# GpSimd's additions, remainders and kappa products given to VectorE and to DMAs, and masked copies set between conv products

## The edit

- The meta tokens: a DMA of the GpSimd queue copies 16 columns and a second one adds the others in place (accum_op), straight from memory; the sync queue's load and its tile go.
- x_lo of the FFN's normed input goes from GpSimd to VectorE (four low_pair).
- w_lo of tiles 3 and 6 of the second block goes to VectorE; VectorE's and ScalarE's order of the norm, the x split, the shifts and the scalings around tiles 2 to 5 is changed.
- The four products for kappa and beta go to VectorE as three (one forms -kk * a_gate, which two products then use); the two scalar_tensor_tensor for beta become plain products.
- GpSimd does conv product 0, then the masked copies and f_t of group 0, then conv products 1 to 3.
- TensorE waits for glu_ready behind the first group's turns in place of ahead of them.

```diff
@@ sync
-                if t == 8:
-                    sp.wait_ge(norm_part, 4)
-                    sp.dma_start(meta_sb, meta_t).then_inc(second_loaded, 16)
-                elif t == 14:
+                if t == 14:
                     sp.dma_start(second_sb, second).then_inc(second_loaded, 16)
@@ gpsimd
-            for q in range(4):
-                two = slice(2 * q, 2 * q + 2)
-                pool.wait_ge(high_part, 4 * X_NORM2 + q + 1)
-                pool.tensor_tensor(x_lo[:, two, 0:TX], sq[:, two, 0:TX], x_hi[:, two, 0:TX].bitcast(F32),
-                                   ALU.subtract).then_inc(x_split, 1)
-            pool.wait_ge(second_loaded, 32)
             pool.wait_ge(norm_part, 4)
-            pool.tensor_copy(hx[:, :, 0:N_META], meta_sb[:, :, 0:N_META]).then_inc(meta_added, 1)
-            pool.tensor_tensor(hx[:, :, N_META:FRAME], hx[:, :, N_META:FRAME], meta_sb[:, :, N_META:FRAME], ALU.add).then_inc(meta_added, 1)
-            pool_splits(B_IN2 + 1, N_TILES)
-            pool.wait_ge(cexp_ready, 2)
-            pool.wait_ge(shifted, F_V + 1)
-            pool.tensor_tensor(kappa, k_new, e_neg, ALU.mult).then_inc(kappa_ready, 1)
-            pool.wait_ge(kappa_ready, 1)
-            pool.tensor_tensor(e_neg, a_gate, e_neg, ALU.mult).then_inc(kappa_ready, 1)
-            pool.wait_ge(cexp_ready, 4)
-            pool.tensor_tensor(kappa_end, k_new, e_end, ALU.mult).then_inc(kappa_ready, 1)
-            pool.wait_ge(kappa_ready, 3)
-            pool.tensor_tensor(e_end, a_gate, e_end, ALU.mult).then_inc(kappa_ready, 1)
+            pool.dma_start(hx[:, :, 0:N_META], meta_t[:, :, 0:N_META]).then_inc(meta_added, 16)
+            pool.dma_start(hx[:, :, N_META:FRAME], meta_t[:, :, N_META:FRAME], accum_op=ALU.add).then_inc(meta_added, 16)
             pool.wait_ge(glu_ready, 1)
-            pool.wait_ge(second_loaded, 32)
-            for m in range(4):
+            pool.wait_ge(second_loaded, 16)
+            def conv_multiply(m):
                 if m >= 2:
                     pool.wait_ge(conv_summed, m - 1)
                 windows = bass.AP(tensor=glu.tensor, offset=glu[:, m, :].offset, ap=[list(glu[:, m, :].ap[0]), [1, TO], [1, TAPS]])
                 pool.tensor_tensor(conv_prod[:, m % 2], windows, ...
+            conv_multiply(0)
@@ gpsimd, behind the masked copies and f_t of group tg
+                if tg == 0:
+                    for m in range(1, 4):
+                        conv_multiply(m)
@@ tensor
-            pe.wait_ge(glu_ready, 1)
             pe.wait_ge(up_ready, 12)
             pe.wait_ge(feats_ready, 2)
...
             turn_in(0, range(16))
+            pe.wait_ge(glu_ready, 1)
             pe.wait_ge(kappa_ready, 4)
             grams(0, 0, "lt")
@@ vector
             split_low(dve, B_FFN + RAW_UP + 1)
+            for q in range(4):
+                low_pair(X_NORM2, q, TX)
             scale_raw(B_FFN + 2, 2, TX)
...
             def low(s):
-                split_low(dve, B_IN2 + s, slots=(0, 1))
+                split_low(dve, B_IN2 + s)
             low(2)
             norm_scale(4, T2, 3)
+            norm_pair(0, hx, T2, "mix2")
+            low(3)
+            norm_pair(1, hx, T2, "mix2")
+            low_pair(X_NORM4, 0, T2)
             scale_raw(B_IN2, 0, T2)
-            norm_pair(0, hx, T2, "mix2")
+            norm_pair(2, hx, T2, "mix2")
+            low_pair(X_NORM4, 1, T2)
+            norm_pair(3, hx, T2, "mix2")
+            low_pair(X_NORM4, 2, T2)
             shift(F_LOW, zl[:, 0, :], 12)
+            low_pair(X_NORM4, 3, T2)
             scale_raw(B_IN2 + 1, 1, T2)
-            norm_pair(1, hx, T2, "mix2")
+            low(4)
             shift(F_K, zk[:, 0, :], 4)
-            norm_pair(2, hx, T2, "mix2")
-            norm_pair(3, hx, T2, "mix2")
-            for q in range(4):
-                low_pair(X_NORM4, q, T2)
-            low(4)
             scale_raw(B_IN2 + 2, 2, T2)
+            low(5)
             shift(F_K + 1, zk[:, 1, :], 5)
-            low(5)
...
             shift(F_V + 2, zv[:, 2, :], 10)
+            dve.wait_ge(cexp_ready, 4)
+            dve.tensor_tensor(kappa_end, k_new, e_end, ALU.mult).then_inc(kappa_ready, 1)
+            dve.tensor_tensor(kappa, k_new, e_neg, ALU.mult).then_inc(kappa_ready, 1)
...
             dve.tensor_tensor(alpha, kk, e_prev, ALU.mult)
+            dve.wait_ge(kappa_ready, 2)
+            dve.scalar_tensor_tensor(out=k_new, in0=kk, scalar=-1.0, in1=a_gate, op0=ALU.mult, op1=ALU.mult).then_inc(kappa_ready, 1)
             shift(F_V + 3, zv[:, 3, :], 11)
-            dve.wait_ge(kappa_ready, 4)
-            dve.scalar_tensor_tensor(out=beta, in0=kk, scalar=-1.0, in1=e_neg, op0=ALU.mult, op1=ALU.mult)
-            dve.scalar_tensor_tensor(out=beta_end, in0=kk, scalar=-1.0, in1=e_end, op0=ALU.mult, op1=ALU.mult)
+            dve.wait_ge(kappa_ready, 3)
+            dve.tensor_tensor(beta_end, k_new, e_end, ALU.mult).then_inc(kappa_ready, 1)
+            dve.tensor_tensor(beta, k_new, e_neg, ALU.mult)
             dve.tensor_tensor(rho, z_r, e_cum, ALU.mult).then_inc(feats_ready, 1)
@@ scalar
-            act.wait_ge(raw_scaled, RAW4 + 1)
-            shift_copy(F_LOW, zl[:, 0, :], 12)
-            act.wait_ge(raw_scaled, RAW4 + 2)
-            shift_copy(F_K, zk[:, 0, :], 4)
             split_high(act, B_IN2 + 4)
             act.wait_ge(tiles_used, B_IN2 + 3)
             for q in range(4):
                 act.wait_ge(norm_part, 4 + q + 1)
                 act.activation(x_hi[:, 2 * q:2 * q + 2, :], sq[:, 2 * q:2 * q + 2, :], ACT.Copy).then_inc(high_part, 1)
+                if q == 1:
+                    act.wait_ge(raw_scaled, RAW4 + 1)
+                    shift_copy(F_LOW, zl[:, 0, :], 12)
+            act.wait_ge(raw_scaled, RAW4 + 2)
+            shift_copy(F_K, zk[:, 0, :], 4)
```

More of the change, by code:

```diff
@@ L223, in bass_transformer_pair @@
         masks_sb = room(N_MASKS)
-        meta_sb = carve(masks_at, KD, FRAME)
         cmp_at = at[0]
@@ L762, in _ @@
             pool.memset(zeros[:], 0.0).then_inc(pool_filled, 1)
[L763 to L767, removed]
-            for q in range(4):
-                two = slice(2 * q, 2 * q + 2)
-                pool.wait_ge(high_part, 4 * X_NORM2 + q + 1)
-                pool.tensor_tensor(x_lo[:, two, 0:TX], sq[:, two, 0:TX], x_hi[:, two, 0:TX].bitcast(F32),
-                                   ALU.subtract).then_inc(x_split, 1)
-            pool.wait_ge(second_loaded, 32)
-            pool.wait_ge(norm_part, 4)
-            pool.tensor_copy(hx[:, :, 0:N_META], meta_sb[:, :, 0:N_META]).then_inc(meta_added, 1)
-            pool.tensor_tensor(hx[:, :, N_META:FRAME], hx[:, :, N_META:FRAME], meta_sb[:, :, N_META:FRAME], ALU.add).then_inc(meta_added, 1)
-            pool_splits(B_IN2 + 1, N_TILES)
-            pool.wait_ge(cexp_ready, 2)
-            pool.wait_ge(shifted, F_V + 1)
-            pool.tensor_tensor(kappa, k_new, e_neg, ALU.mult).then_inc(kappa_ready, 1)
-            pool.wait_ge(kappa_ready, 1)
-            pool.tensor_tensor(e_neg, a_gate, e_neg, ALU.mult).then_inc(kappa_ready, 1)
-            pool.wait_ge(cexp_ready, 4)
-            pool.tensor_tensor(kappa_end, k_new, e_end, ALU.mult).then_inc(kappa_ready, 1)
-            pool.wait_ge(kappa_ready, 3)
-            pool.tensor_tensor(e_end, a_gate, e_end, ALU.mult).then_inc(kappa_ready, 1)
+            pool.wait_ge(norm_part, 4)
+            pool.dma_start(hx[:, :, 0:N_META], meta_t[:, :, 0:N_META]).then_inc(meta_added, 16)
+            pool.dma_start(hx[:, :, N_META:FRAME], meta_t[:, :, N_META:FRAME], accum_op=ALU.add).then_inc(meta_added, 16)
             pool.wait_ge(glu_ready, 1)
-            pool.wait_ge(second_loaded, 32)
-            for m in range(4):
+            pool.wait_ge(second_loaded, 16)
+            def conv_multiply(m):
                 if m >= 2:
@@ L1273, in low_rank @@
                 if n == 0:
-                    pe.wait_ge(second_loaded, 32)
+                    pe.wait_ge(second_loaded, 16)
                 pe.wait_ge(lowrank_ready, (1, 1, 2)[n])
@@ L2100, in _ @@
             dve.wait_ge(tiles_used, B_FFN + 3 * NF)
-            dve.wait_ge(meta_added, 2)
+            dve.wait_ge(meta_added, 32)
             norm_rows(3, "ffn_post", lambda q: low_raw(1, q, hx, "mix2"))
@@ L2711, in _ @@
             row_root_act(3)
-            act.wait_ge(meta_added, 2)
+            act.wait_ge(meta_added, 32)
             raw_act(1, hx, "mix2", lambda q: act.wait_ge(norm_out, 4 + q + 1))
```

## The computation

```python
def second_block(x, meta_tokens, g_mix, w_in, ...):
    h = jnp.concatenate([meta, x], axis=1)               # 16 + 256 tokens
    z = rmsnorm(h, g_mix[l]) @ w_in[l]
    conv_val, conv_gate, rwkv_in, gate_logits = jnp.split(z, IN_SPLITS, axis=-1)
    y_a = conformer_conv(...)                            # glu, 31 taps, layer norm, silu, w_out
    y_b = rwkv7_mix(...)
    ...
def conformer_conv(val, gate, conv_w, conv_b, ...):
    u = val * jax.nn.sigmoid(gate)
    y = lax.conv_general_dilated(u, conv_w[:, None, :], ..., feature_group_count=CONV_CH) + conv_b
def rwkv7_mix(z, mu, ...):
    zf = zf + (token_shift(zf) - zf) * mu
    decay = jnp.exp(-jnp.exp(w)); a = jax.nn.sigmoid(a0 + la @ a_up)
    kk = kk * lax.rsqrt(jnp.maximum(jnp.sum(kk * kk, axis=-1, keepdims=True), 1e-24))
    k = k * (1.0 + (a - 1.0) * k_a)
    o = wkv7_scan(...)      # S = S*w - (S kk)(kk a) + v k ; o = S r
```

## The kernel as it stood

| | |
|---|---|
| time, median of 3 | 699.71 us |
| span of the profiled execution, core 4 | 694.3 us |
| cores, shortest and longest | 681.7, 694.3 us |
| busy: TensorE, VectorE, ScalarE, GpSimd | 549.7, 424.1, 278.4, 121.2 us |
| chain that ended last, by engine | PE 56%, DVE 14%, issue 11%, DMA 11%, ACT 5%, POOL 2% |
| GpSimd, x_lo of the FFN's input (line 772), 4 | 6.3 us |
| GpSimd, w_lo (line 618), 2 | 5.0 us |
| GpSimd, meta copy and addition (lines 776, 777) | 0.3 + 4.1 us |
| GpSimd, four products of kappa (lines 783 to 789) | 2.5 us each |
| GpSimd, conv products (line 798), 4 | 8.6 us |
| GpSimd, masked copies (line 811), 4; f_t (line 818), 2 | 7.6; 7.7 us |

### Its profile

The page is one execution under the profiler, slowest core; times in us unless marked ns, Lnnn a source line. Parts: engine busy times, 40 slices in busy tenths (PEclk is TensorE's granted clock), DMA queues, the critical chain, the costliest instruction groups (busy, mean ns, idle before and its releaser), DMA issues.

```text
span 694.3 us, 13479 instructions; the slowest of 8 cores (681.7 to 694.3 us)
## 1 busy us (share of the span) xinstructions
PE 549.7 (79%) x4975; PEld 467.9 (67%) x4975; DVE 424.1 (61%) x757; ACT 278.4 (40%) x504; POOL 121.2 (17%) x92
## 2 busy tenths in 40 slices
PE   6999999998899999999968997979968780000555
PEld 6997988877788999999957775968856350000121
DVE  4678776668787777777769684384353238867000
ACT  5466456545545555555556472412421012001000
POOL 0000000001220000000001134261100005878650
PEclk8999999999999999999999898989988595555555
DMA  7796422632566875556531136902783705999992
GB/s 206 203 317 213 157 93 92 199 104 89 183 226 194 241 258 189 185 183 197 192 126 61 61 129 226 313 2 91 279 308 124 302 3 173 327 341 314 338 366 87
DMA packets 34078, 133.47 MB, mean 192 GB/s; under 512 B 3808, under 2 KB 5344, under 8 KB 30432
## 3 DMA queue, kind: packets, MB, share of 16 engines
q1 hardware_dynamic: 24800, 99.07, 42.9%
q0 software_dynamic: 9216, 33.56, 14.3%
HBM read 132.49 MB, written 0.13 MB: 191 GB/s over the span
## 4 chain that ended last, share of the span: by engine, by line
PE 56%; DVE 14%; issue 11%; DMA 11%; ACT 5%; POOL 2%; DVEq 0%; ACTq 0%; SPq 0%; POOLq 0%
PE psum L862 17%; PE psum L904 7%; PE psum L920 6%; PE psum L1373 5%; DMA big<-expert_v,big 5%; PE psum L1219 4%; PE psum L1166 3%; DMA big<-expert_u,big 3%; POOL big L833 2%; DVE w_lo L618 2%; PE psum L1456 2%; ACT w_hi L604 1%; DMA ring<-w_in 1%; DVE sq L1800 1%; PE psum L1353 1%
## 5 line engine op out<-in xcount | busy, mean ns | idle before, releaser
L618 DVE TENSOR_TENSOR w_lo<-ring,w_hi 128x1024 fp32r<-128x1024 f32 x105 | 128.1, 1220 | 50.3 <-ACT w_hi L604 50.0
L604 ACT ACTIVATE w_hi<-ring 128x1024 fp32r<-128x1024 f32 x107 | 112.5, 1056 | 53.6 <-DVE big L2062 22.4
L862 PE MATMUL psum<-x_hi,w_hi 128*128 128x256 f32 (+1 forms) x368 | 107.3, 292 | 9.6 <-DVE w_lo L618 5.2
L862 PE MATMUL psum<-x_lo,w_hi 128*128 128x256 f32 (+1 forms) x368 | 106.8, 290 | 0.0
L862 PE MATMUL psum<-x_hi,w_lo 128*128 128x256 f32 (+1 forms) x368 | 106.6, 290 | 0.0
L1726 PE MATMUL psum<-big 128*32 128x256 f32 x256 | 28.8, 594 | 88.0 <-DVE big L2454 68.4
L1726 PEld LDWEIGHTS psum<-big 128*32 128x32 f32 x256 | 10.6, 153 | 105.6 <-issue 105.3
L862 PEld LDWEIGHTS psum<-x_hi,w_hi 128*128 128x128 f32 x368 | 72.6, 197 | 12.2 <-issue 11.4
L862 PEld LDWEIGHTS psum<-x_lo,w_hi 128*128 128x128 f32 x368 | 72.3, 196 | 0.7
L862 PEld LDWEIGHTS psum<-x_hi,w_lo 128*128 128x128 f32 x368 | 72.6, 197 | 0.0
L920 PE MATMUL psum<-x_hi,w_hi 128*128 128x256 f32 x192 | 57.6, 300 | 2.2 <-DVE w_lo L618 2.0
(11 more groups left out here) (373 smaller groups left out, 1048.0 us busy)
## 6 DMA issues: line engine op xcount, KB each, us to landing
ring<-w_ffn SPq DMA_DIRECT2D x66, 512.0 KB, 4.0
ring<-w_in SPq DMA_DIRECT2D x33, 512.0 KB, 3.8
own_late<-w_own SPq DMA_DIRECT2D x14, 1024.0 KB, 11.1
big<-w_own SPq DMA_DIRECT2D x13, 1024.0 KB, 7.1
big<-w_cmp SPq DMA_DIRECT2D x8, 512.0 KB, 7.3
ring<-w_out SPq DMA_DIRECT2D x8, 512.0 KB, 3.8
big<-w_rg SPq DMA_DIRECT2D x8, 320.0 KB, 5.8
hx<-x_t SPq DMA_DIRECT2D x2, 512.0 KB, 7.8
```

The source lines that it names most:

```text
L604: act.activation(w_hi[:, n % RING, :], ring[:, n % RING, :], ACT.Copy).then_inc(high_ready, 1)
L618: eng.tensor_tensor(w_lo[:, n % RING, :], ring[:, n % RING, :], w_hi[:, n % RING, :].bitcast(F32), ALU.subtract).then_inc(low_ready2 if n ...
L862: mm = pe.matmul(dst, w[:, slot, k * P:(k + 1) * P], x[:, k, t0:t0 + width], start=(n == 0), stop=(n == 3 * len(chunks) - 1))
```

## Expected

TensorE was taken to bound the mixer, with short waits for VectorE, itself slow beside GpSimd. Terms 0.8 + 1.7 + 1 + 2.8 + 4.3 = 10.6 us, 9 kept: 690.7 us, range 686.5 to 696.5.

## Measured

The kernel now needs 1.6% less time.

The changed kernel took 688.06 us (median of 4 runs, 684.35 to 688.56) beside 698.72 us for the kernel before (median of 4): ratio 0.9838, 95% interval 0.981 to 0.9867, 10.7 us faster. In a later series, beside new runs of the kernel before on the same chip, it took 688.44 against 698.49 us: ratio 0.9872 (0.9832 to 0.9913). The ratios are formed from fast executions alone and differ a little from the quotients of the medians, which count all. The forecast was 690.7 us in a range of 686.5 to 696.5.

A forecast was written before the change was run, and what follows sets the result against it.

The forecast's parts named there:

- The carry products: Carry stretch: masked copies and f_t end ahead of split_y, removing TensorE's 3.4 us wait and nearly 1 us more: 4.3 us.
- The wait for the reciprocal of the kk root: Second block, 2.1 us wait: two products lose 2 us contention each, then ScalarE's root is the bound: 1.7 us gained.
- The clock behind that wait: Behind the kk root wait TensorE ran at the lower clock for some 3 us; that shrinks: 1 us gained.
- The glu wait: TensorE's 2.8 us wait for glu is covered by the turns: 2.8 us gained.
- The second block's first tiles: Second block's start, 4.4 us wait for the x split: sooner start, but added remainders on VectorE: 0.8 us gained.
- The step that the x split starts about 3 us sooner: Second block's start: the x split, four deep behind all the norm work, now starts about 3 us sooner.
- the next tiles' remainders: Second block: VectorE also gets tile 3's remainder (1.2 us), and the next tiles' remainders come hardly sooner.
- The FFN: FFN's start: four remainders add 2.6 us on VectorE against about 2.6 us of contention gone: 0.
- something that a later wait would take: Whole sum: 9 us kept of 10.6, as a later wait may take some back.

## Afterwards

### Why the prediction was right, and which of its terms were off

The change made the kernel 10.7 us faster (698.72 to 688.06 us; ratio 0.9838, interval 0.981 to 0.9867), where the forecast was 9 us, from 699.7 to 690.7. **The main cause is that GpSimd forms the masked copies and f_t (the 128x2048 product) before the last three conv products.** In the kernel before, the last masked copy and f_t ran beside VectorE's two split_y products, which took 5.70 us in place of 1.29, and TensorE waited 3.4 us for them and 1.0 us for the masked copies. With f_t alone held back until split_y was done, split_y took 2.27 us, but TensorE then waited 2.7 us for what needs f_t: it has to be away from split_y and early. With the new order alone, the kernel before took 692.92 beside 698.49 us (ratio 0.993, 0.9903 to 0.9958), and TensorE's carry stretch (from the second group's turns over its wait and its carry products to the first gate rows) fell from 17.4 to 11.5 us; with the order alone undone in the changed kernel the stretch was 16.9 us. The order is about half of the gain: beside the same runs of the kernel before, the whole change had the ratio 0.9872 (0.9832 to 0.9913).

Point by point, in TensorE's stretches (medians of the eight cores; the middle is all from the second block's start to the second group's carry values):

- **The carry products: 4.3 us forecast, 5.9 measured** (17.42 to 11.48). The two waits were counted rightly (TensorE's waits in the stretch fell by 4.3 us). What the forecast left out is the clock: the granted clock fell behind that wait. The kernel before, core 4, 462 to 470 us; the columns are the window and its length, each engine's busy time, the granted clock and the DMA share:

```profile
436.00:462.00 26.00, 23.29 (x272) 22.37 (x270) 16.89 (x22) 8.84 (x16) 10.71 (x6) 1.00 0.54 189
462.00:470.00 8.00, 5.69 (x148) 5.39 (x150) 5.98 (x7) 1.64 (x3) 3.33 (x2) 0.57 0.01 2
470.00:500.00 30.00, 30.00 (x424) 25.55 (x420) 11.08 (x27) 10.04 (x17) 2.06 (x2) 1.00 0.51 180
```

  A mean of 0.57 is mostly the lower level, 1.2 GHz in place of 2.4. In the kernel after the clock is whole over all of it (core 2):

```profile
415.00:455.00 40.00, 36.06 (x474) 31.52 (x474) 25.43 (x37) 14.73 (x30) 16.15 (x8) 1.00 0.69 218
455.00:500.00 45.00, 41.23 (x696) 35.69 (x679) 20.58 (x48) 16.39 (x28) 7.39 (x3) 1.00 0.67 208
```

  The carry values' 128 matmuls and what follows up to the next grams took 3.65 us before and 2.66 after, the grams and powers behind them 6.28 and 5.66: 1.6 us, the part that was missing.
- **The wait for the reciprocal of the kk root: 1.7 us forecast, 1.65 measured.** GpSimd's kappa products had held the two bonus products at 2.16 and 2.54 us, 0.28 and 0.29 now; ScalarE's root is then the bound, as forecast. With the kappa products put back on GpSimd all of it came back.
- **The clock behind that wait: 1 us forecast, 1.5 measured (4.73 to 3.22 us for the next tile).** Its reason, that the clock follows the length of this wait, was not borne out. With the kappa products put back on GpSimd and the same wait of 2.1 us, the tile kept 3.22 us on five of eight cores and took 4.2 to 4.3 on three. So a wait of this length does not by itself cost the lower clock; what decides it was not isolated, and that this term came out near its forecast is luck.
- **A wait that the forecast did not have: 1.3 us.** TensorE, now earlier, waits for the weights of the conv projection's second half (3.58 to 4.89 us). It takes back nearly all of what the kappa move gives there: with the kappa products back on GpSimd the projection took 3.58 us again, and the whole middle was only 1.0 us longer. VectorE's three added products of 1.28 us each were not what TensorE waited for: the last product ends at 422.3, and VectorE's bonus product then waits 1.1 us for TensorE.
- **The glu wait: 2.8 us forecast, 2.6 measured ahead of the turns**, of which 0.7 went into the turns and first grams (5.63 to 6.34). These now wait 0.6 us for ScalarE's copies and 0.7 us for glu itself. Before, they waited for neither, but behind the glu wait the lower clock held them on four of the eight cores: 6.3 us there, 4.9 on the other four. Core 4 was one of the four, with a granted clock of 0.57 from 432 to 436 us:

```profile
432.00:436.00 4.00, 4.00 (x32) 3.67 (x32) 0.00 (x0) 2.93 (x6) 3.29 (x2) 0.57 1.01 276
```

  Put back in front of the turns, the wait made the middle 1.6 us longer.
- **The second block's first tiles: 0.8 us forecast, 1.9 measured** (25.65 to 23.78). The step that the x split starts about 3 us sooner came near: behind the block's start the first x_lo began at 16.4 us before (core 4) and at 13.8 after (core 2), and TensorE's waits for x_lo fell from 4.2 to 2.6 us. The forecast then let the next tiles' remainders take most of this back. They came as late as it said (the next tile's w_lo at 18.9 and 19.1 us), but TensorE did not wait for them. A part of the gain was not counted: GpSimd's w_lo of tile 3 had held one of VectorE's two norm products, so that they took 3.04 us in place of 0.91. VectorE and GpSimd of the kernel before, core 4:

```profile
375.62 3.04 DVE L1800 SCALAR_TENSOR_TENSOR sq<-hx,kept_sb,rms 128x272 f32<-128x272 f32 x2
```

```profile
375.74 2.62 POOL L618 TENSOR_TENSOR w_lo<-ring,w_hi 128x1024 fp32r<-128x1024 f32 x1 [167.75 <-ACT w_hi L604]
```

- **The FFN: nothing forecast, 0.7 us less measured, as a loss and a gain.** At its start TensorE waits for w_lo that stand behind VectorE's four remainders (34.73 to 35.43 us). Other executions took 34.1 and 34.8 us without these remainders on VectorE and 34.7 to 35.5 with them, so the loss is small and uncertain. Further on, the meta addition on GpSimd had held a VectorE product of 128x256 at 3.61 us, 0.43 elsewhere; VectorE and GpSimd of the kernel before, core 4:

```profile
204.66 3.61 DVE L2084 TENSOR_TENSOR big<-big 128x256 f32<-128x256 f32 x1
```

```profile
203.93 4.05 POOL L777 TENSOR_TENSOR hx<-hx,big 128x1792 f32<-128x1792 f32 x1
```

  TensorE lost 2.0 us there (core 4). With the accumulating DMA that is gone: the rest of the FFN took 151.8 us in every profiled kernel that has the DMA and 153.2 to 154.3 in the three that have the addition. No run undoes the DMA or the remainders alone.

The sum: 10.6 us was added up and 9 kept for something that a later wait would take. The middle got 11.1 us shorter (142.22 to 131.10) and the FFN 0.7, close to the 10.7 of the time. That 10.6 came so near is in part luck. It lacked 3.2 us of gain (1.6 and 0.5 of clock, 1.1 in the first tiles), and it lacked 2.2 us of loss (1.3 for the weights, 0.9 of the glu wait, which did not go whole).

Behind the middle, the stretch up to the experts' values was 127.4 us before and 131.0 after in the profiled executions. It was 130.1 and 129.3 in two others without the whole change (the order alone; f_t held back), and 128.8, 130.1, 131.6 and 131.3 in four others of the changed kernel or of it with one part undone. Executions of one kernel differ there by 2.2 us, so no gain or loss of the change can be read from it, and a loss of 1 to 2 us is not excluded.

The Trainium skill, GPSIMD Engine Reference, sections "Specifications" and "Key points", says that GpSimd shares its SBUF interfaces with VectorE and contends with VectorE's instructions that have two SBUF inputs or a 2-port mode. The trace agrees: the products held here all read at least two SBUF operands (5.70 against 1.29 us for split_y), while the eight masked gram products, which read PSUM and one SBUF operand, took 3.81 us alone (436.08 us, kernel before) and 3.81 beside a masked copy (470.05 us).

### What to carry to other kernels

An elementwise instruction on GpSimd is priced by what VectorE does at the same time: look in the timeline for VectorE products that take several times their usual length, and move the GpSimd instruction (or its order) so that it stands beside PSUM reads or idle time instead. Putting a long GpSimd product early, in front of work with slack, gave about half of this gain: the later conv products cost nothing, as the sum that needed the last one started 1.5 us behind its end. Count with each removed wait whether the granted clock had fallen behind it, and which load the earlier engine will then meet.

### What the runs showed of the hardware that was not expected

- A VectorE product with two SBUF inputs that starts while a GpSimd product runs is not merely slowed: it ends right behind it. The bonus products ended at 413.48 and 416.12 us, GpSimd's kappa products beside them at 413.33 and 415.97; the second split_y product ended at 464.16, f_t at 463.62. The first began beside the last masked copy and ended at 460.13, 0.55 us behind the copy (459.58), though f_t had begun by then. The GpSimd side paid little: f_t took 4.08 us there and 3.63 alone. So in these rows the cost is up to the rest of the GpSimd instruction, however small the VectorE product (3.61 us for one of 128x256). Even a copy of 128x6 with one SBUF input was held, 0.58 us in place of 0.16, up to the end of GpSimd's x_lo.

```profile
410.79 2.54 POOL L783 TENSOR_TENSOR big<-big 128x1088 f32<-128x1088 f32 x1 [18.30 <-DVE big L2116]
413.47 2.50 POOL L785 TENSOR_TENSOR big<-big 128x1088 f32<-128x1088 f32 x1
```

```profile
411.32 2.16 DVE L2174 TENSOR_TENSOR big<-big 128x128 f32<-128x128 f32 x1
```

```profile
176.68 0.58 DVE L2062 COPY big<-big 128x6 f32<-128x6 f32 x1
```

- A wait of 2.1 us was followed by the lower clock on six of eight cores in the kernel before, on seven with its order alone changed, on all eight with f_t held back, and on three in the changed kernel with the kappa products put back (read from the next tile, 4.2 to 4.7 us in place of 3.2). The waits of 1.0 and 1.1 us ahead of the carry products, with f_t held back, were not (granted clock 1.00 from 456 to 464 us); the wait of 2.7 us behind them was (0.50 from 466 to 472 us). Core 4 of that kernel:

```profile
461.00:464.00 3.00, 2.32 (x128) 1.94 (x128) 0.00 (x0) 0.29 (x1) 3.00 (x1) 1.00 0.00 0
466.00:472.00 6.00, 5.19 (x48) 5.22 (x48) 4.23 (x8) 0.00 (x0) 2.04 (x2) 0.50 0.01 3
```

- The second carry values hold a pause with no releaser in the trace; their stretch takes 6.2 to 10.0 us, by core, over all the kernels. Its cause is open.
